# Head normalisation moved beside the dilated projections, preparations beside the first projection, modulation sums as rounded matmuls

## What was changed

- Head normalisation (`HeadNorm`) becomes a guest of the stage that projects the dilated queries and keys: squares and sums ahead of that stage's units, root at step 0, scaling at steps 1 to 4, one head's transposes at each of the steps 5 to 12, and the emptying of the banks at 6 to 13. The gain is applied per partition when a bank is emptied, in place of a pass over each row block. Its block is gone.
- The inputs of the preparations are loaded by SP during P1, into ring slots that P1 has released. The normalisation of the gating values, the attention tables, `tanh`, and `silu` of `c` move into P1. In what is left of the stage, the two halves of the compressed blocks share instructions, and the gates come first on TensorE. The eight transposes of the gating result go to the operands stage.
- Rotation's and lambda's inputs are issued by SP in place of ScalarE.
- The modulation's sum over partitions: two products of 512 columns, of a rounded matrix of ones with the high and the low part of the sums, in place of four float32 products with one column each. ScalarE makes the high part, VectorE the low one, and VectorE then takes the diagonal out of the bank with a product by the identity and a sum.
- The row turn by classes: squares are taken from the buffer, not from the copied row.

```diff
-    def turn(self, pe):
-        k, c = self.kernel, self.turns
-        pe.wait_ge(*k.ada_used.at(2 * c + 2))
-        for j in range(4):
-            ins = pe.matmul(k.bank[7][:, 4 * c + j:4 * c + j + 1], self.acc[:, c % 2, j * P:(j + 1) * P], k.ones[:, 0:1],
-                            start=True, stop=True)
-        ins.then_inc(*k.mod_turned.one())
-        self.turns += 1
...
+        c = self.due(n, 0)
+        if c is not None:
+            act.wait_ge(*k.ada_used.at(2 * c + 2))
+            if c:
+                act.wait_ge(*k.mod_summed.at(c))
+            act.activation(self.hi, self.acc[:, c % 2, :], ACT.Copy).then_inc(*k.mod_first.one())
...
+        c = self.due(n, 2)
+        if c is not None:
+            pe.wait_ge(*k.mod_second.at(c + 1))
+            if c:
+                pe.wait_ge(*k.mod_kept.at(c))
+            else:
+                pe.wait_ge(*k.mod_ones.at(1))
+            pe.matmul(k.bank[7], self.ones, self.hi, start=True, stop=False)
+            pe.matmul(k.bank[7], self.ones, self.lo[c % 2], start=False, stop=True)\
+              .then_inc(*k.mod_summed.one())
...
+    def vector(self, dve, n):
+        k = self.kernel
+        for _ in range(self.steps(n)):
+            if self.ops < self.HALVES * self.OPS:
+                self.multiply(dve)
+        c = self.due(n, 1)
+        if c is not None:
+            dve.wait_ge(*k.mod_first.at(c + 1))
+            acc = self.acc[:, c % 2, :]
+            dve.tensor_tensor(self.lo[c % 2], acc, self.hi.bitcast(F32), ALU.subtract).then_inc(*k.mod_second.one())
+        c = self.due(n, 3)
+        if c is not None:
+            dve.wait_ge(*k.mod_summed.at(c + 1))
+            own = self.acc[:, c % 2, :].rearrange("p (j q) -> p j q", j=4)
+            dve.tensor_tensor(own, k.bank[7].rearrange("p (j q) -> p j q", j=4),
+                              k.ident[:].unsqueeze(1).broadcast_to([P, 4, P]), ALU.mult).then_inc(*k.mod_row.one())
+            dve.wait_ge(*k.mod_row.all())
+            dve.tensor_reduce(k.mods[:, self.l, 4 * c:4 * c + 4], own, AX_X, ALU.add).then_inc(*k.mod_kept.one())
...
-        if self.by_class is not None:
+        if self.by_class is None:
+            self.squares.square(act, k, row)
+        else:
             src = self.by_class[:, k % 2, :]
-            act.activation(row, src, ACT.Copy).then_inc(*kernel.act_order.one())
-            row = src
-        self.squares.square(act, k, row)
+            self.squares.square(act, k, src)
+            act.activation(row, src, ACT.Copy).then_inc(*kernel.turned_over.one())
...
+    def squares(self, act):
+        k = self.kernel
+        for i in range(NT):
+            if i >= 2:
+                act.wait_ge(*k.heads_summed.at(i - 1))
+            act.activation(self.sq[:, i % 2, :], self.o[:, i, :], ACT.Square).then_inc(*k.heads_squared.one())
...
+    def sums(self, dve):
+        k = self.kernel
+        for i in range(NT):
+            dve.wait_ge(*k.heads_squared.at(i + 1))
...
+    def empty(self, h, eng):
+
+        k = self.kernel
+        eng.wait_ge(*k.heads_turned.at(h + 1))
+        return self.out[:, h, :], k.bank[self.BANK + h % 2][:]
+
+    def scalar(self, act, step):
+        k = self.kernel
+        if step == 0:
+            act.wait_ge(*k.heads_summed.at(NT))
+            act.activation(self.ms, self.ms, ACT.Ln).then_inc(*k.log_done.one())
+            act.wait_ge(*k.log_done.at(1))
+            act.activation(self.ms, self.ms, ACT.Exp, scale=-0.5).then_inc(*k.root_done.one())
+        h = step - 6
+        if 0 <= h < ND and h % 2 == 0:
+            to, from_ = self.empty(h, act)
+            act.activation(to, from_, ACT.Identity, scale=self.gain).then_inc(*k.heads_out_act.one())
+
+    def vector(self, dve, step):
+        k = self.kernel
+        i = step - 1
+        if 0 <= i < NT:
+            dve.wait_ge(*k.root_done.at(1))
+            x = self.o[:, i, :].rearrange("p (h e) -> p h e", h=ND)
+            dve.tensor_tensor(x, x, self.ms[:, i, :].unsqueeze(2).broadcast_to([P, ND, P]), ALU.mult)\
+               .then_inc(*k.heads_scaled.one())
+        h = step - 6
+        if 0 <= h < ND and h % 2:
+            to, from_ = self.empty(h, dve)
+            dve.tensor_scalar(to, from_, self.gain, None, ALU.mult).then_inc(*k.heads_out_dve.one())
...
+    def tensor(self, pe, step):
+        k, h = self.kernel, step - 5
+        if 0 <= h < ND:
+            if h == 0:
+                pe.wait_ge(*k.heads_scaled.at(NT))
+            if h >= 2:
+                pe.wait_ge(*(k.heads_out_dve if h % 2 else k.heads_out_act).at(h // 2))
+            for i in range(NT):
+                ins = pe.transpose(k.bank[self.BANK + h % 2][:, i * P:(i + 1) * P], self.o[:, i, h * P:(h + 1) * P],
+                                   k.ident[:])
+            ins.then_inc(*k.heads_turned.one())
...
-            eng.dma_start(kernel.subln[:, l, :], a["subln_g_a_2"][l:l + 1].broadcast_to([P, P])).then_inc(*landed.dma())
+            eng.dma_start(kernel.subln[:, l:l + 1], a["subln_g_a_2"][l:l + 1].rearrange("l p -> p l"),
+                          allow_slow_non_contiguous=True).then_inc(*landed.dma())
...
+                    if (name, i) == ("zz", 1):
+                        act.wait_ge(*self.mixed_dve.after(("shift", 6)))
+                        act.activation(rwT[0:E, 6, 1:], rwT[0:E, 6, 1:], ACT.Tanh).then_inc(*layer_act.step("tanh"))
+                        act.activation(self.cond, self.par[:, PAR["c_2"]:PAR["c_2"] + ND], ACT.Silu)\
+                           .then_inc(*self.act_order.one())
+                    if (name, i, kind) == ("ab", 1, "tokens"):
+                        act.preload_act_table_set(LN_AND_EXP)
...
+                def normalise():
+
+                    dve.wait_ge(*self.evac_act.at(NT))
+                    dve.wait_ge(*self.mixed_dve.after(("shift", 6)))
+                    did(dve.tensor_reduce(mean, groups(value), AX_X, ALU.add), "mean0")
+                    after("mean0")
+                    did(ts_(mean, mean, 1.0 / E, None, ALU.mult), "mean")
+                    yield
+                    after("mean")
+                    did(tt(groups(value), groups(value), over(mean), ALU.subtract), "centred")
+                    yield
+                    after("centred")
...
+                    dve.wait_ge(*layer_act.after("root"))
+                    did(tt(groups(value), groups(value), over(rstd), ALU.mult), "normed0")
+                    yield
...
+                    dve.wait_ge(*self.pool_order.at(4))
+                    for h in range(H):
+                        s = -8.0 * SLOPES[h]
+                        ts_(sel[:, h, :], dist, s, None, ALU.mult).then_inc(*self.dve_order.one())
+                        ts_(win[:, h, :], dist[:, P:], s, None, ALU.mult).then_inc(*self.dve_order.one())
+                        ts_(cmp[:, :, h, :], seen, s, None, ALU.mult).then_inc(*self.dve_order.one())
+                    dve.wait_ge(*self.dve_order.all())
+                    did(ts_(seen, seen, 0.0, None, ALU.is_ge), "tables")
...
+                normal = normalise()
+                steps_at = {22: 1, 23: 2, 24: 1, 26: 1, 27: 2, 29: 1}
                 for t, (name, kind, i, lo, n) in enumerate(tiles):
+                    for _ in range(steps_at.get(t, 0)):
+                        next(normal)
...
+                signal, value_ = self.w.released[5]
+                sp.wait_ge(signal.sem, value_)
+                landed = self.prepared
+                sp.dma_start(self.sg_gain, a["sg_ln_gain"].broadcast_to([P, MIX])).then_inc(*self.sg_landed.dma())
+                sp.dma_start(self.sg_bias, a["sg_ln_bias"].broadcast_to([P, MIX])).then_inc(*self.sg_landed.dma())
+                sp.dma_start(self.sg_rows, a["sg_w_s"][0].rearrange("g t s -> t g s")).then_inc(*self.sg_landed.dma())
+                for j in range(2):
+                    sp.dma_start(self.cmp_pos[0:E, j, :], a["nsa_cmp_pos"][0].rearrange("j p e -> (j p) e"))\
+                      .then_inc(*landed.dma())
+                    sp.dma_start(self.cmp_w1[half(j)], a["nsa_cmp_w1"][0, j].rearrange("(p e) h -> e p h", e=E))\
+                      .then_inc(*landed.dma())
+                    sp.dma_start(self.cmp_w2[0:E, j], a["nsa_cmp_w2"][0, j]).then_inc(*landed.dma())
+                sp.dma_start(self.rw_w0a0[:, 0:MIX], a["rw_w0"].broadcast_to([P, MIX])).then_inc(*landed.dma())
+                sp.dma_start(self.rw_w0a0[:, MIX:], a["rw_a0"].broadcast_to([P, MIX])).then_inc(*landed.dma())
+                sp.dma_start(self.rw_up[0:E, :], a["rw_w_up"][0]).then_inc(*landed.dma())
+                sp.dma_start(self.rw_up[E:P, :], a["rw_a_up"][0]).then_inc(*landed.dma())
+                signal, value_ = self.w.released[6]
+                sp.wait_ge(signal.sem, value_)
+                sp.dma_start(self.gdn_dtb, a["gdn_dt_bias"].broadcast_to([P, H])).then_inc(*landed.dma())
+                sp.dma_start(self.gdn_alog, a["gdn_a_log"].broadcast_to([P, H])).then_inc(*landed.dma())
```

(163 more changed lines are left out.)

314 lines of the change are left out of this document (133 added, 181 removed).

## The program it belongs to

```python
def first_block(...):              # one hybrid layer, then the final norm
    h = rmsnorm(x, norm_gain)
    proj = h @ w_in                # split into the inputs of four mixers and of the merge's gates
    ys = (gated_deltanet(...),     # chunked delta rule; g = -exp(a_log) * softplus(a + dt_bias)
          spatial_gating(...),     # layernorm of v in groups of 64, tril(w_s) @ v + b_s, times u and silu(z)
          rwkv7_time_mix(...),     # decay from w0 + tanh(wd) @ w_up, a = sigmoid(a0 + ad @ a_up)
          native_sparse_attention(...))   # compressed, selected and windowed keys
    mixed = sum(sigmoid(gate_i) * (ys[i] @ w_branch[i]) for i in range(4))
    return rmsnorm(x + mixed @ w_out, final_gain)

def second_block(...):
    cos, sin = rope_tables(positions)
    cond = silu(c)
    for l in range(2):
        mod = cond @ ada_w[l] + ada_b[l]          # 6 * 1024 modulation values
        shift_m, scale_m, gate_m, shift_f, scale_f, gate_f = split(mod, 6)
        h = rms_norm(x, norm_mix_g[l]) * (1.0 + scale_m) + shift_m
        qa, ka, va, qb, kb, vb, gates = split(h @ w_in[l])
        qa, ka = (apply_rope(rms_norm(t, qk_gain_a[l, j]), cos, sin) for j, t in enumerate((qa, ka)))
        oa = diff_attention(qa, ka, va, lam)      # 8 heads of 128
        oa = rms_norm(oa, subln_g_a[l]) * (1.0 - lam_init)
        qb, kb = (apply_rope(rms_norm(t, qk_gain_b[l, j]), cos, sin) for j, t in enumerate((qb, kb)))
        ob = ...                                  # three dilated windows, mixed by their log-sum-exps
        g_a, g_b = split(sigmoid(gates + gate_bias[l]), 2)
        x = x + gate_m * ((g_a * (oa @ w_branch_a[l]) + g_b * (ob @ w_branch_b[l])) @ w_out[l])
        h = rms_norm(x, norm_mlp_g[l]) * (1.0 + scale_f) + shift_f
        x = x + gate_f * (square(relu(h @ w_mlp_up[l])) @ w_mlp_down[l])
    return x
```

## The kernel as it stood

| what | value |
|---|---|
| time, median of 3 runs | 2890.76 us (2886.28 to 2893.64) |
| the profiled execution, its own time | 2882.78 us |
| span of its trace | 2881.0 us |
| TensorE matmuls (PE) busy | 2600.3 us, 90% |
| VectorE (DVE) busy | 1601.1 us, 56% |
| ScalarE (ACT) busy | 1047.2 us, 36% |
| GpSimd (POOL) busy | 22.1 us, 1% |
| mean granted TensorE clock | 0.944 |

### One profiled run, no edit

How to read it: one execution, slowest core, us unless ns; L and a number is a source line. 1 busy time by engine, 2 the same in 40 slices (tenths; PEclk the granted TensorE clock), 3 DMA queues, 4 the chain that set the end, 5 groups by cost and what they waited for, 6 DMA issues and landing times. The chain is left out here.

```text
span 2881.0 us, 37978 instructions
## 1 busy us (share of the span) xinstructions
PE 2600.3 (90%) x15005; PEld 2078.3 (72%) x15005; DVE 1601.1 (56%) x3039; ACT 1047.2 (36%) x2148; POOL 22.1 (1%) x68
## 2 busy tenths in 40 slices
PE   6986688799889897889989999899979999899999
PEld 5875577688668656767768888687557777688887
DVE  5616756766566586353366765553865333454444
ACT  3225432333355364352332222353644432322221
POOL 0002000000000000000000000000000000000000
PEclk8996888899989998999999999999989999899999
DMA  4220020466412200203335553221002223222220
GB/s 147 78 55 5 10 58 3 132 206 191 152 59 88 93 1 15 84 25 95 112 129 178 184 181 117 88 84 63 30 1 71 53 72 106 88 88 88 102 103 30
DMA packets 212218, 249.56 MB, mean 87 GB/s; under 512 B 13295, under 2 KB 125898, under 8 KB 212042
## 3 DMA queue, kind: packets, MB, share of 16 engines
q1 hardware_dynamic: 178608, 194.22, 20.9%
q10 hardware_dynamic: 33434, 52.91, 5.6%
HBM read 243.70 MB, written 2.10 MB: 85 GB/s over the span
## 5 line engine op out<-in xcount | busy, mean ns | idle before, releaser
L2378 ACT ACTIVATE weights_hi<-weight_ring 128x512 fp32r<-128x512 f32 (+1 forms) x240 | 143.9, 602 | 427.3 <-PE bank L2432 392.6
L2400 DVE TENSOR_TENSOR weights_lo<-weight_ring,weights_hi 128x512 fp32r<-128x512 f32 (+1 forms) x240 | 156.2, 654 | 230.7 <-ACT weights_hi L2378 230.5
L3061 ACT ACTIVATE weights_hi<-weight_ring 128x1024 fp32r<-128x1024 f32 x128 | 135.2, 1057 | 262.9 <-PE bank L3157 261.6
L2432 PE MATMUL bank<-h_hi,weights_hi 128*128 128x512 f32 x512 | 209.8, 410 | 15.8 <-DVE h_lo L2400 8.9
L3157 PE MATMUL bank<-h_hi,weights_hi 128*128 128x512 f32 x512 | 204.4, 399 | 13.0 <-DVE h_lo L422 12.2
L2585 PE MATMUL bank<-chunk_hi,h_hi 128*128 128x512 f32 x448 | 185.2, 413 | 21.2 <-DVE h_lo L422 17.4
L2432 PE MATMUL bank<-h_lo,weights_hi 128*128 128x512 f32 x512 | 204.0, 398 | 0.0
L3157 PE MATMUL bank<-h_lo,weights_hi 128*128 128x512 f32 x512 | 203.6, 398 | 0.0
L2432 PE MATMUL bank<-h_hi,weights_lo 128*128 128x512 f32 x512 | 202.0, 395 | 0.0
L3157 PE MATMUL bank<-h_hi,weights_lo 128*128 128x512 f32 x512 | 201.8, 394 | 0.0
L3157 PE MATMUL bank<-hidden_hi,weights_hi 128*128 128x512 f32 x512 | 199.8, 390 | 0.0
(11 more groups left out here) (487 smaller groups left out, 5377.8 us busy)
## 6 DMA issues: line engine op xcount, KB each, us to landing
arena<-in_ada_w ACTq DMA_DIRECT2D x48, 1024.0 KB, 5.3
weight_ring<-in_w_in SPq DMA_DIRECT2D x21, 2048.0 KB, 7.6
weight_ring<-in_w_in SPq DMA_DIRECT2D x65, 512.0 KB, 5.3
weight_ring<-in_w_mlp_up SPq DMA_DIRECT2D x16, 2048.0 KB, 8.9
weight_ring<-in_w_mlp_down SPq DMA_DIRECT2D x16, 2048.0 KB, 8.0
weight_ring<-in_w_out SPq DMA_DIRECT2D x6, 2048.0 KB, 7.9
weight_ring<-in_w_in SPq DMA_DIRECT2D x10, 1024.0 KB, 7.6
weight_ring<-in_w_branch_a SPq DMA_DIRECT2D x16, 512.0 KB, 6.4
```

The costliest lines, as they stand in the source:

```text
L2378: act.activation(hi, src, ACT.Copy).then_inc(*hi_done.one())
L2400: dve.tensor_tensor(lo, src, hi.bitcast(F32), ALU.subtract).then_inc(*lo_done.one())
L2432: ins = pe.matmul(out, ws[a_][:, n % PIECES, k - k0, :], tile["x"][b_][:, k, :], start=k + a_ + b_ == 0, stop=last[n] and k == k1 - 1 and ...
L3061: act.activation(ws[0][:, t % 2], src[t // 4][:, :, c % 4 * P:c % 4 * P + P], ACT.Copy)\
```

## Forecast, written ahead of the run

TensorE was taken to bound most of the kernel, 90% of the span. The terms, 26 - 2 + 28 + 2 + 9 + 2 + 2 + 7 = 74 us, off 2891 gave 2817 us, between 2798 and 2848.

## Timing with the edit

| | median | runs |
|---|---|---|
| before | 2891.32 us | 2886.28 to 2893.64, 4 runs |
| changed | 2799.08 us | 2794.18 to 2806.41, 4 runs |

A forecast was written before the change was run, and what follows sets the result against it.

The forecast's parts named there:

- Head normalisation: Two blocks of 21.4 and 21.3 us, about 20 each disappearing: 28 us net in all, plus 2 us because the clock holds.
- Preparations: Stage of 47 us before sparse attention: TensorE's 17 us and a tail of about 4 remain, 26 us saved.
- What preparations gave up: Operands stage: pays back 2 us for the transposes moved into it.
- The first output product: TensorE idles 12.81 us behind ScalarE's DMA issues; moving these to SP saves 9 us, and 2 us of clock.
- Lambda's inputs: Loads issued by SP in place of ScalarE: 2 us saved.
- Modulation: 24 groups of four products, 0.95 us each, about halved by two fp32r products: 10 us, 7 counted for VectorE's added operations.
- The strongest way to the other side: Each of 24 modulation groups stalls TensorE 4 us, 96 us against the 74, ending at 2913 us; slower overall given 0.02.

## Looking back

### Why the forecast was short

The main cause of the measured 92 us is that TensorE no longer stands still in three places: around head normalisation, in preparations, and ahead of the first output product. Putting head normalisation back into its own block alone made the kernel 41.2 us slower (2840.28 against 2799.08), loading the preparations' inputs in their stage alone 12.0, running the moved vector work behind the matmuls of the first projection, and not beside them, alone 20.8, and issuing the rotation's and lambda's inputs on ScalarE alone 11.6. Only the modulation's part, 9.9 us, is TensorE time saved by a cheaper operation. The forecast named these places and gave them 74 us in all.

Between the two profiled executions the span fell by 76.3 us, and that 74 lies so near is partly luck. Head normalisation gave 37.1 us for the 30 forecast and modulation 9.6 for 7. Preparations with what they gave up gave 22.2 for 24, the first output product 8.6 for 11 and lambda's inputs nothing for 2. By the medians the forecast was 18 us short. Term by term:

- **Preparations, forecast 26 us: mis-sized, 30 to 35.** The forecast let "TensorE's 17 us and a tail of about 4 us remain", and both were too long. The 17.02 us were read from a stretch at a granted clock of 0.50, behind two rests of TensorE, 9.71 and 6.42 us, for which the changed kernel has one of 2.76. In two kernels that have this stage unchanged from the changed one (head normalisation in its own block, or the old modulation sum), the same 164 matmuls ran at a clock of 1.00: TensorE was busy 9.00 us, a tail of some 2 remained, and the stretch from the last matmul of the first projection to sparse attention took 13.96 us, against 49.29 before. In the changed kernel's own profiled execution the clock had fallen to half speed at 206.6 us, 1.4 us after TensorE had begun. There TensorE was busy 14.99 us, and the same stretch took 19.70. In the trace with the rotation's inputs back on ScalarE it took 15.47. The Trainium skill's page "TensorE: Matmul & The Clock Gate", section "What's actually happening", says of the number of matmuls that a kernel runs at half clock at its start that "it's run-variable"; the traces agree, and show it in the middle of a program.
- **What preparations gave up, forecast 2 us: more.** The operands stage takes 49.43 us with the gating's transposes in the profiled execution (45.46 before), and 44.67 to 49.4 in the other traces. Sparse attention takes 72.01 us in place of 68.63, at a clock of 0.83 in place of 0.87, and 71.5 to 72.3 in every other trace of a changed kernel. Its work is the same; why its clock is lower behind a shorter stage was not tried.
- **Head normalisation, forecast 28 us and 2 for the clock: mis-sized, 37.1 between the profiled executions, and with its block alone put back 38.7 in the traces and 41.2 in time.** The blocks vanished as forecast: the stretch between TensorE's last matmul of differential attention and its first of the dilated projections fell from 21.6 and 21.4 us to 1.3, by 20.4 and 20.1. The step that was off is the charge of 6 us in each layer for transposes and waits. The dilated projections with the guest took 80.88 and 81.82 us, against 78.43 and 80.83 alone in the kernel before, 2.5 and 1.0 more, and against 80.46 and 80.66 in the kernel with the block put back. Four transposes take 0.44 us between others, the 32 thus 3.5. Part of that fell into TensorE's waits for VectorE, which shrank from 4.9 and 4.4 us to 3.8 in each layer. ScalarE's and VectorE's squares and sums, 6.5 us from first to last, stand beside the products of the first row block and the start of the second, and TensorE does not wait for them.
- **The first output product, forecast 9 us and 2 for the clock: the 9 held.** TensorE's gap fell from 12.81 to 4.26 us. The product itself took 45.36 us before and 45.39 after, and 45.99 to 46.17 in four other traces with a short gap: no clock was gained. The Trainium skill's page "DMA: Bandwidth & Descriptors", section "Issuing engines are not separate DMA queues", says that the time on the sequencer that is saved by issuing on several engines is "usually small relative to the DMA itself". Here it was the whole price: 13 issues filled ScalarE's queue for 8.9 us ahead of its first split.
- **Lambda's inputs, forecast 2 us: nothing.** The values stage of layer 0 took 47.65 us before and 47.68 after. ScalarE's issues there, from 945.23 to 948.46 us, stood beside products that TensorE had begun at 945.26.
- **Modulation, 10 us, of which 7 were counted: 9.6.** Merge fell by 6.4 us and the feed-forward products by 3.2, and both came back when the old sum alone was put back (merge took 233.57 us again, against 227.13). Another 0.6 us fell in the sums behind the feed-forward products, from 6.92 to 6.32; a trace with the new way took 6.93 there too, so it is not counted. The discount for VectorE's added operations was the error: VectorE's busy time in merge rose from 161.8 to 179.2 us of 227, and TensorE stayed busy for all but 0.02 us of the stage.

The strongest way to the other side, a wait of 4 us in each of the 24 modulation groups, did not come: TensorE's matmuls stood idle in front of the new products for 1.3 us in the whole trace, in five of the 24 groups, all in the feed-forward stage.

What stays open: 92.2 us by the medians stand against 76.3 between the two profiled executions. Of the difference, 7.3 us is that the changed kernel's profiled execution was its slowest, and 8.5 that the one of before was faster than its median. Preparations at full clock, 13.96 us in place of 19.70, would account for 5.7 of the first; that the other executions ran them so is not shown, as none of them was profiled. For the 8.5 no trace shows a place. Two smaller moves have no tried cause: recurrences took 2.5 us less, and the queries and keys of the two layers 1.4 and 1.3 us more, at a clock of 0.91 in place of 0.95.

### What to carry to other kernels

When a change shortens a rest of TensorE, its busy time read from the stretch behind that rest may be a half-clock time: here 17.02 us at a clock of 0.50 became 9.00 at 1.00 and 14.99 at 0.65. Give both ends as a range before it enters the sum. Short work of other engines in a block of its own cost its whole chain here, 20 us in each layer; as a guest of a stage that TensorE bounds it cost 1 to 2.5 us. DMA issues on the engine that has the first split of a stage were on the path, 8.9 us for 13 of them; four issues at the start of a stage whose first inputs were ready cost nothing.

### What was not expected of the hardware

The length of one short stage moved with the point at which TensorE's clock fell. Where it fell at 206.6 us, inside the stage, the stretch took 19.70 us at a mean clock of 0.65. In two kernels that differ elsewhere it fell behind the stage, at 218.07 and 217.23 us, and the same instructions took 13.96 at 1.00. A float32 product with a single moving column was not cheap: a group of four, recorded as eight, held TensorE for 0.9 us (from 554.11 to the next product at 554.92, and 0.09 more until the one behind it), while two rounded products with 512 columns held it for 0.46.
